# Hyena stage: row-half layout with paired 64-row matmuls, a hand-written order of steps, and exchange DMAs begun by SyncE

## The chip, the cores and the metric

The kernel runs on the 8 NeuronCores of one Trainium2 chip. Each core has a TensorE (PE), a VectorE (DVE), a ScalarE (ACT), a GpSimd (POOL) and a SyncE (SP), which run their own instruction streams and meet at semaphores. The metric is the device time in microseconds of the slowest core. The profile is one execution; its rows are those of core 7, the slowest.

## The reference

One layer of a diffusion backbone on 2048 latent tokens (a grid of 32 rows by 64) and 128 context tokens. The part that the change touches is the Hyena branch: two long convolutions over the whole sequence for 512 channels, each by FFT of twice the length, with filters that come out of a small network.

```python
hy = dwconv1d(hy_in, p['hy_conv_w'], p['hy_conv_b']).astype(jnp.float32)
v, x1, x2 = jnp.split(hy, 3, axis=-1)
k_f = hyena_filter_fft(x.shape[1], ...)          # taps = (h @ w3) * decay, then rfft
z = x1 * fft_long_conv(v, k_f[:, 0], p['hy_bias'][0])
z = x2 * fft_long_conv(z, k_f[:, 1], p['hy_bias'][1])

def fft_long_conv(u, k_f, bias):
    U = jnp.fft.rfft(u, n=2 * L, axis=1)
    y = jnp.fft.irfft(U * k_f[None], n=2 * L, axis=1)[:, :L]
    return y + u * bias
```

## The kernel before

Three stages follow one another: `in_proj` (normalisation, input projection, depthwise convolutions, RG-LRU), `hyena`, and `tail` (output projection and FFN). Each core computes all positions of the Hyena branch and then keeps its own window, so nothing passes between cores. The change is in `hyena` and in the layout that `in_proj` hands to it.

**Tiles and turns.** 512 channels are four tiles (`ct`) of 128, and each tile has two convolutions (`order` 0: input `v`, gate x1; `order` 1: input `z`, gate x2, of which only the core's window of 384 positions is wanted). That makes eight turns. In a turn the FFT of 4096 points is done as 64 by 64 with fp32 matmuls. The steps of one turn, each cut into batches `j` that fill one PSUM bank of 512 words:

- `turn_rows` (4 batches of 4 transposes, L1319) brings positions on partitions; ACT evicts to `rows` (L1458).
- `first` (8 batches of one 128x512 matmul, L1325): the first FFT stage. A transposed tile holds 32 grid rows by 4 columns; each of the two `first_t[:, j % 2]` tables uses 64 of the 128 partitions and is zero in the rest. ACT evicts to one of four `sent` slots (L1465).
- An **exchange** through DRAM that regroups frequencies: `first_send` (ACT issues the DMA, L1449) and, two batches later, `first_fetch` (SP waits until that slot has landed, then issues, L1253). A slot is written again only when its send has landed.
- `second` (8 batches of 4 matmuls, L1333): ACT copies the bank's halves swapped (L1480, L1481), POOL multiplies them by the filter's imaginary part (L1533), DVE multiplies by the real part (L1561) and adds (L1565).
- `back1` (8 batches, L1341; ACT evicts, L1484), `turn_pairs` (8 batches, L1349; ACT, L1496), `back2` (4 batches of 8 matmuls, L1356; DVE adds the bias, L1571; POOL multiplies by the gate into `z`, L1543).
- For the filter of the turn after: `taps` (8 batches, L1366; DVE, L1583), `f_first` (8 batches, L1370; ACT, L1471), an exchange of its own (L1452, L1263), `f_second` (8 batches, L1378; ACT L1489 and L1490, DVE L1590 and L1591).
- Small work: context steps (`ctx_*`, L1386 to L1419) and the late adaLN products (`ada`, L1430, `ada_turn`, L1434), whose weights ACT loads (L1518).

**What sets the order.** Every engine walks through the same list of steps (`each_turn`) and does its part of each, in order, so the list fixes the order on all five engines at once. The list is made by `interleave`, which spreads lists evenly over one another, from `CONV_FIRST`, `CONV_MIDDLE`, `CONV_LAST`, `FILTER_FIRST` and `FILTER_SECOND`. `CONV_CHAIN` is the sequence of convolution batches; batch number n uses PSUM bank n modulo 4 and waits until batch n - 4 is evicted. Filter batches share three banks in the same way.

**Bulk loads** are SP's: gates and the store of `z` at `bulk_middle` (L1223, L1226, L1234), `v` or `decay` and `w3` of the next tile at `bulk_last`, just ahead of `turn_pairs` (L1219, L1215, L1216), and `load_tables` before the first turn (back table 2 MB, gates 1 MB, two adaLN weights; L1266, L1223, L1269).

**The start.** Before turn 0 there is a filter for turn 0 (`FILTER_ONCE`), then `CONV_FIRST` of turn 0 with the first four `f_second`. In `in_proj`, `convolve` makes `v`, x1 (kind "h") and x2 (kind "o") on DVE: one `tensor_scalar` and two `scalar_tensor_tensor` over 2048 positions for an "h" (L657, L661).

Of the kernel before, what the change touches and what calls it, by code (L numbers as in the profile page):

```python
# [13 lines left out]
P = 128  # L14
D_MODEL = 1024
KM = D_MODEL // P
# [139 lines left out]
for _name, _width in (("hidden", POS), ("w3", 2 * P), ("filter_first_table", P), ("v", T), ("first_table", 2 * P),  # L156
# [9 lines left out]
EARLY_LOADED = ["filter", "v", "first_table", "second_table", "ctx_rolled_table", "ctx_back_table", "back1_table", "gates"]  # L166

# [22 lines left out]
def in_proj(nc, sem, d, keep):  # L190


    with ExitStack() as ctx:
# [136 lines left out]
        with nc.Block() as block:  # L330
# [282 lines left out]
            def _(dve):  # L613
# [4 lines left out]
                def ends(t, m, column):  # L618

                    at, own_width = (HALO_LAT, OWN_LAT) if m == LAT else (CTX_AT + HALO_CTX, OWN_CTX)  # L620
                    return t[:, at + column:at + column + (CORES - 1) * own_width + 1:own_width]

                def convolve(n):
# [29 lines left out]
                    for tap in range(first_tap, 4):  # L653
                        for to, at, width in ((0, 0, width_lat), (CTX_AT, PAD_AT_CTX - PAD_AT_LAT, SEQ_CTX)):
                            source, out = padded[:, at + tap:at + tap + width], y[:, to:to + width]
                            if tap == first_tap:
                                last = nc.vector.tensor_scalar(out, source, weight(tap),  # L657
                                                               params[:, cb0 + channel:cb0 + channel + 1],
                                                               ALU.mult, ALU.add)
                            else:  # L660
                                last = nc.vector.scalar_tensor_tensor(out=out, in0=source, scalar=weight(tap), in1=out,  # L661
                                                                      op0=ALU.mult, op1=ALU.add)
# [4 lines left out]
                    for n_back, (column, value, tap) in enumerate(back):  # L667
# [3 lines left out]
                        for m in (LAT, CTX):  # L671
                            count = ends_lat if m == LAT else CORES
                            out = ends(y, m, column)[:, :count]
# [383 lines left out]
def interleave(*lists):  # L1057

    keyed = [((i + 0.5) / len(x), n, i) for n, x in enumerate(lists) for i in range(len(x))]
    return [lists[n][i] for _, n, i in sorted(keyed)]  # L1060


def moved(stages, *names):

    out = []
    for stage, j in stages:
        out.append((stage, j))
        if stage in names:
            out.append((stage + "_send", j))
            if j >= 2:  # L1070
                out.append((stage + "_fetch", j - 2))
            if j == 7:
                out += [(stage + "_fetch", 6), (stage + "_fetch", 7)]
# [3 lines left out]
def one_ahead(producer, consumer):  # L1077

    return [(producer, 0)] + [x for j in range(8) for x in ((producer, j + 1), (consumer, j)) if x[1] < 8]


def numbered(stage, *which):
# [1305 lines left out]
```

## Time and profile before

| | us |
|---|---|
| median of 3 runs | 1445.87 (1444.34 to 1445.96) |
| profiled execution, its time | 1448.91 |
| profiled execution, span of core 7 | 1447.1 |
| spans of the other cores | 1419.0 to 1444.8 |
| `in_proj` until PE starts on the hyena stage | 0 to 531.5 |
| filter for turn 0, and turn 0 | 531.5 to 642.5 |
| turns 1 to 6 (six turns) | 642.5 to 1051.6 |
| turn 7 | 1051.6 to 1117.7 |
| tail | 1117.7 to 1447.1 |

A turn is counted here from its first `turn_rows` on PE to the next turn's. fp32 matmuls appear in the trace as two instructions each, so one `first` batch is "x2" and a batch of four 128x128 matmuls is "x8"; a transpose is one. A piece of the timeline shows the start, the length and what is in it; since matmuls overlap, the time of a batch is read from start to start. "PEclk" is the share of the full TensorE clock (2.4 GHz) that was granted; the other level is 1.2 GHz.

### The profile page before, as it was taken

To read this page: it belongs to the slowest core of one execution; us is meant where nothing else is said; L and a number is where in the kernel's file an instruction comes from. 1 tells how busy PE (TensorE), PEld (TensorE's weight loads), DVE (VectorE), ACT (ScalarE), POOL (GpSimd) and SP (SyncE) were. 2 spreads that over 40 slices of the span, in tenths; PEclk is the share of its full clock that TensorE was granted. 3 is DMA by queue.
4 is the path that set the end of the run, shared out by engine and by line. 5 is a ranking of instruction groups with operands and counts; after the bars stand their busy time and mean duration, and the time that the engine had idled before them with its cause. 6 is when DMAs were issued, how large, how long until landed. Compare 5 with 4: busy or idle time off the path is not lost. (4 is left out here: it accounts for less than half of the span.)

```text
span 1447.1 us, 20910 instructions; the slowest of 8 cores (1419.0 to 1447.1 us)
## 1 busy us (share of the span) xinstructions
PE 1280.0 (88%) x7908; PEld 1078.1 (75%) x7908; DVE 886.0 (61%) x1411; ACT 717.0 (50%) x1266; POOL 409.1 (28%) x376
## 2 busy tenths in 40 slices
PE   5498999999999957699999999999977958999997
PEld 1376777877886755587877788787857847999996
DVE  5687567676767663355454545554533866999843
ACT  4563451453352815366666666565654435554531
POOL 4254322322323310132121202130313466232211
PEclk9689999999999979899999999999988989999998
DMA  8640111111111098748295839475570422444451
GB/s 262 184 134 30 46 62 44 60 55 36 60 55 41 4 251 251 236 145 253 94 255 165 248 98 293 146 201 151 178 217 20 155 73 73 146 146 146 149 194 38
DMA packets 125459, 195.23 MB, mean 135 GB/s; under 512 B 16622, under 2 KB 87662, under 8 KB 121710
## 3 DMA queue, kind: packets, MB, share of 16 engines
q1 hardware_dynamic: 102608, 144.60, 34.0%
q10 hardware_dynamic: 22752, 49.29, 9.9%
q8 instruction: 64, 1.05, 0.3%
q14 instruction: 35, 0.29, 0.1%
HBM read 146.69 MB, written 46.96 MB: 134 GB/s over the span
## 5 line engine op out<-in xcount | busy, mean ns | idle before, releaser
L1533 POOL TENSOR_TENSOR early<-early,home 128x512 f32<-128x512 f32 x64 | 85.5, 1340 | 352.2 <-ACT early L1481 352.2
L1789 PE MATMUL tail_banks<-tail_in_hi,tail_w_split 128*128 128x272 f32 (+1 forms) x656 | 148.8, 317 | 0.8 <-POOL tail_w_split L1957 0.8
L976 PE MATMUL in_banks<-xh_rest,in_w_hi 128*128 128x512 f32 (+2 forms) x384 | 137.9, 359 | 0.0
L976 PE MATMUL in_banks<-xl_rest,in_w_hi 128*128 128x512 f32 (+2 forms) x384 | 135.2, 352 | 0.0
L976 PE MATMUL in_banks<-xh_rest,in_w_lo 128*128 128x512 f32 (+2 forms) x384 | 135.2, 352 | 0.0
L1590 DVE COPY home<-filter_bank 64x512 f32<-64x512 f32 x64 | 44.4, 694 | 132.3 <-PE filter_bank L1378 75.0
L443 ACT ACTIVATE padded<-in_banks 128x384 f32<-128x384 f32 (+1 forms) x80 | 33.8, 466 | 169.0 <-PE in_banks L976 74.7
L1789 PEld LDWEIGHTS tail_banks<-tail_in_hi,tail_w_split 128*128 128x128 f32 x656 | 112.6, 189 | 1.1 <-issue 1.0
L1789 PE MATMUL tail_banks<-tail_in_lo,tail_w_split 128*128 128x272 f32 (+1 forms) x328 | 103.9, 317 | 0.0
L1366 PEld LDWEIGHTS filter_bank<-early 128*128 128x128 f32 x512 | 67.8, 198 | 35.0 <-issue 34.4
L2054 DVE SCALAR_TENSOR_TENSOR ffn_hidden<-grid,tail_early,ffn_hidden 128x256 f32<-128x256 f32 x176 | 87.3, 496 | 7.7 <-ACT grid L1919 2.2
L1583 DVE TENSOR_TENSOR hy_by_channel<-filter_bank,early 128x512 f32<-128x512 f32 x64 | 44.3, 692 | 77.0 <-PE filter_bank L1366 75.5
L1366 PE MATMUL filter_bank<-early 128*128 128x128 f32 x512 | 70.2, 283 | 14.5 <-PEq L330 14.5
L1378 PEld LDWEIGHTS filter_bank<-f_spectrum,early 128*128 128x128 f32 x512 | 65.9, 197 | 21.5 <-issue 19.4
L976 PEld LDWEIGHTS in_banks<-xl_rest,in_w_hi 128*128 128x128 f32 x384 | 72.3, 188 | 8.8
L976 PEld LDWEIGHTS in_banks<-xh_rest,in_w_hi 128*128 128x128 f32 x384 | 72.2, 188 | 8.7
L976 PEld LDWEIGHTS in_banks<-xh_rest,in_w_lo 128*128 128x128 f32 x384 | 72.2, 188 | 8.7
L1333 PE MATMUL conv_bank<-hy_spectrum,early 128*128 128x128 f32 x512 | 70.7, 286 | 6.8 <-DVE hy_spectrum L1561 4.4
L1378 PE MATMUL filter_bank<-f_spectrum,early 128*128 128x128 f32 x512 | 70.4, 283 | 7.1 <-issue 6.4
L1333 PEld LDWEIGHTS conv_bank<-hy_spectrum,early 128*128 128x128 f32 x512 | 64.9, 198 | 15.7 <-issue 9.4
L976 PE MATMUL in_banks<-xh_first,in_w_hi 128*128 128x512 f32 x160 | 69.4, 434 | 7.9 <-POOL in_w_lo L140 4.8
L1471 ACT ACTIVATE f_sent<-filter_bank 128x512 f32<-128x512 f32 x64 | 38.2, 597 | 75.0 <-PE filter_bank L1370 72.7
(251 smaller groups left out, 3295.5 us busy)
## 6 DMA issues: line engine op xcount, KB each, us to landing
swap_f_first_dram<-f_sent ACTq DMA_DIRECT2D x64, 256.0 KB, 5.8
f_spectrum<-swap_f_first_dram SPq DMA_DIRECT2D x64, 256.0 KB, 6.2
swap_first_dram<-hy_sent ACTq DMA_DIRECT2D x64, 256.0 KB, 3.7
hy_spectrum<-swap_first_dram SPq DMA_DIRECT2D x64, 256.0 KB, 5.0
tail_early<-w_up_in SPq DMA_DIRECT2D x29, 512.0 KB, 3.8
in_w_whole<-w_in_in SPq DMA_DIRECT2D x20, 512.0 KB, 3.7
home<-x_rows_in SPq DMA_DIRECT2D x17, 512.0 KB, 7.8
pre_dram<-in_result SPq DMA_DIRECT2D x8, 1088.0 KB, 4.9
```

The lines of the kernel that those rows point to most:

```text
L443: last = nc.scalar.activation(padded[:, to:to + width], bank[:, first:first + width], ACT.Copy)
L976: last = pe.matmul(by_tile(out, b), weight[:, u, k], in_block(first, rest, b, k), start=(k == 0 and j == 0), stop=(k == KM - 1 and j == 2))
L1333: last = pe.matmul(four(bank)[:, q], second_t[:, g], spectrum[:, g], start=True, stop=True)
L1366: last = pe.matmul(four(bank)[:, q], hidden[:, rt * P:rt * P + P], w3[:, f_order(order, turn)], start=True, stop=True)
L1378: last = pe.matmul(four(bank)[:, q], second_t[:, 4 * j + q], f_spectrum[:, 4 * j + q], start=True, stop=True)
L1471: nc.scalar.activation(f_sent[:, j % 4].rearrange("p q c -> p (q c)"), filtered, ACT.Copy).then_inc(out[stage], 1)
L1533: nc.gpsimd.tensor_tensor(swapped[:, j % 2], swapped[:, j % 2], f_im[:, 4 * j:4 * j + 4], ALU.mult).then_inc(cross_ready, 1)
L1583: nc.vector.tensor_tensor(flat4(taps[:, j % 2]), filtered, flat4(decay[:, 4 * j:4 * j + 4]), ALU.mult).then_inc(out[stage], 1)
L1590: nc.vector.tensor_copy(to[64:128], filtered[64:128])
L1789: last = pe.matmul(out, weight[:, slot, i], value(k), start=(first and i == 0 and j == 0), stop=(final and i == tiles - 1 and j == 2))
L2054: last = nc.vector.scalar_tensor_tensor(out=lat, in0=grid[:, f % 2, dy:dy + OWN_LAT // GRID_W, dx:dx + GRID_W], scalar=tap_weight(f, dy, d ...
```

## The change

**Layout.** For kind "h" (`v`, x1) `convolve` now writes the latent positions as two half-grids, [half][row][32 columns] and not [row][64 columns]: each tap is two DVE instructions, one for each half, with runs of 32. A transposed tile of `turn_rows` then holds, in partitions 0 to 63, positions of the left half and, in 64 to 127, those of the right one. `z` of order 0 has this layout; that of order 1 the natural one, so `back2`'s DVE part is two instructions there. The table `back2_t` is permuted to match, `first_table` shrinks from 128x256 to 128x128.

**`first` in pairs.** Batches j - 1 and j are computed together at odd j by two matmuls of 64 rows, one on partitions 0 to 63 and one on 64 to 127, into two banks. There are as many matmuls as before; none has zeros in it. PE does nothing at an even j, and at an odd one waits for both banks.

**Order.** `interleave` and the lists give way to four strings of steps: `START` (filter for turn 0 mixed with the first half of turn 0), `FIRST` (rest of turn 0), `BOTH` (turns 1 to 6), `LAST` (turn 7). A letter is a step: r turn_rows, f first, s second, b back1, p turn_pairs, k back2, t taps, g f_first, h f_second, H f_second of the same turn's filter, a ada, A ada_turn, C context, M0 bulk_middle, M1 bulk_last, L0 load_tables.

**DMA queues.** Both exchanges' sends go from ACT to SP, which issued the fetches already. All bulk loads of the stage and the store of `z` go from SP to ACT, except the tail's early loads.

```diff
+START = in_order("t0 t1 g0 C1 t2 r0 t3 g1 g2 g3 t4 g4 t5 g5 t6 g6 r1 t7 g7 L0 f0 C4 f1 f2 f3 r2 h0 f4 f5 h1 r3 f6 h2 "
+                 "h3 f7 h4 h5 h6 h7")
+FIRST = in_order("C0 t0 g0 t1 C1 M0 g1 C2 t2 t3 t4 g2 g3 t5 a0 g4 t6 s0 A0 s1 g5 t7 s2 b0 s3 a1 s4 b1 A1 s5 g6 b2 s6 "
+                 "g7 s7 b3 a2 b4 b5 b6 b7 A2 a3 p0 p1 p2 p3 A3 p4 h0 M1 p5 k0 h1 k1 h2 p6 p7 C3 k2 h3 C4 k3")
+BOTH = in_order("r0 r1 f0 f1 f2 f3 t0 r2 H4 f4 t1 f5 H5 r3 H6 C0 f6 H7 f7 g0 C1 t2 t3 g1 t4 g2 C2 g3 t5 t6 M0 t7 g4 "
+                 "s0 a0 g5 s1 A0 s2 g6 b0 g7 s3 s4 a1 b1 s5 b2 A1 s6 s7 b3 b4 b5 a2 b6 A2 b7 a3 p0 p1 p2 A3 p3 p4 C3 "
+                 "p5 k0 h0 h1 k1 p6 M1 p7 C4 k2 h2 h3 k3")
+LAST = in_order("r0 r1 f0 f1 f2 f3 H4 r2 f4 f5 H5 r3 f6 f7 H6 H7 C0 C2 a0 A0 a1 M0 s0 s1 A1 s2 b0 s3 a2 s4 b1 s5 b2 "
+                 "A2 s6 s7 b3 b4 a3 b5 b6 A3 b7 p0 p1 p2 C3 p3 p4 p5 k0 k1 p6 p7 k2 k3")
...
             @block.sync
...
+                    elif stage == "first_send":
+                        sp.wait_ge(out["first"], turn * 8 + j + 1)
+                        sp.dma_start(d["swap_first"][j], sent[:, j % 4]).then_inc(sent_done[j % 4], 16)
...
             @block.tensor
             def _(pe):
                 def batch(stage, j, ct, order, turn, f_turn):
+                    if stage == "first" and j % 2 == 0:
+                        return
...
-                        last = pe.matmul(bank, first_t[:, j % 2], rows[:, j // 2 * 4:j // 2 * 4 + 4]
-                                         .rearrange("p s c -> p (s c)"), start=True, stop=True)
+                        for half in range(2):
+                            at = slice(64 * half, 64 * half + 64)
+                            last = pe.matmul((conv_bank[:, (CONV_CHAIN.index((stage, j)) - 1) % 4, :], bank)[half],
+                                             first_t[at, 0], rows[at, j // 2 * 4:j // 2 * 4 + 4]
+                                             .rearrange("p s c -> p (s c)"), start=True, stop=True)
...
             @block.scalar
...
-                    if stage == "first_send":
-                        act.wait_ge(out["first"], turn * 8 + j + 1)
-                        nc.scalar.dma_start(d["swap_first"][j], sent[:, j % 4]).then_inc(sent_done[j % 4], 16)
...
+                    if stage in ("load_tables", "bulk_middle", "bulk_last"):
+                        loads(act, stage, ct, order, turn)
```

PE at the beginning of a turn of order 1, before: `conv_bank<-ident,hy_z` is `turn_rows`, `conv_bank<-early 128x512` is `first`, `f_spectrum` is `f_second`, `filter_bank<-early 128x128` is `taps`.

```order
L1319 MATMUL conv_bank<-ident,hy_z 128x128 x8
L1325 MATMUL conv_bank<-early 128x512
L1378 MATMUL filter_bank<-f_spectrum,early 128x128 x4
L1325 MATMUL conv_bank<-early 128x512
L1319 MATMUL conv_bank<-ident,hy_z 128x128 x4
L1325 MATMUL conv_bank<-early 128x512
L1378 MATMUL filter_bank<-f_spectrum,early 128x128 x4
L1325 MATMUL conv_bank<-early 128x512
L1319 MATMUL conv_bank<-ident,hy_z 128x128 x4
L1378 MATMUL filter_bank<-f_spectrum,early 128x128 x4
L1325 MATMUL conv_bank<-early 128x512 x3
```

The same engine and place in the changed kernel.

```order
L1323 MATMUL conv_bank<-ident,hy_z 128x128 x8
L1331 MATMUL conv_bank<-early 128x512 x4
L1376 MATMUL filter_bank<-early 128x128 x4
L1323 MATMUL conv_bank<-ident,hy_z 128x128 x4
L1388 MATMUL filter_bank<-f_spectrum,early 128x128 x4
L1376 MATMUL filter_bank<-early 128x128 x4
L1331 MATMUL conv_bank<-early 128x512 x2
L1388 MATMUL filter_bank<-f_spectrum,early 128x128 x4
L1323 MATMUL conv_bank<-ident,hy_z 128x128 x4
L1388 MATMUL filter_bank<-f_spectrum,early 128x128 x4
```

The eight matmuls of `first` now stand in three groups (4, 2 and 2), and two `taps` batches have come in between them.

SP in the same part of a turn, before: only the fetches, each behind the landing of its slot.

```order
L1253 DMA hy_spectrum<-swap_first_dram 16x32x128 [waits hy_sent0_done]
L1253 DMA hy_spectrum<-swap_first_dram 16x32x128 [waits hy_sent1_done]
L1253 DMA hy_spectrum<-swap_first_dram 16x32x128 [waits hy_sent2_done]
L1253 DMA hy_spectrum<-swap_first_dram 16x32x128 [waits hy_sent3_done]
L1253 DMA hy_spectrum<-swap_first_dram 16x32x128 [waits hy_sent0_done]
```

SP in the changed kernel, same place.

```order
L1276 DMA swap_first_dram<-hy_sent 128x512 [waits first_out] x3
L1260 DMA hy_spectrum<-swap_first_dram 16x32x128 [waits hy_sent0_done]
L1276 DMA swap_first_dram<-hy_sent 128x512 [waits first_out]
L1260 DMA hy_spectrum<-swap_first_dram 16x32x128 [waits hy_sent1_done]
L1276 DMA swap_first_dram<-hy_sent 128x512 [waits first_out]
L1260 DMA hy_spectrum<-swap_first_dram 16x32x128 [waits hy_sent2_done]
```

From the fourth send on, a send stands behind a fetch that waits for an earlier send to land.

ACT before turn 0, before: evictions of `f_first` and of `first`, each with its send.

```order
L1471 ACTIVATE f_sent<-filter_bank 128x512
L1452 DMA swap_f_first_dram<-f_sent 128x512
L1458 ACTIVATE early<-conv_bank 128x512 x2
L1465 ACTIVATE hy_sent<-conv_bank 128x512
L1449 DMA swap_first_dram<-hy_sent 128x512
```

ACT in the changed kernel, same place.

```order
L1477 ACTIVATE f_sent<-filter_bank 128x512
L1238 DMA early<-back_table_in 128x4096
L1209 DMA early<-pre_dram 128x2176
L1241 DMA early<-w_ada_late_in 128x1024
L1241 DMA wada_late<-w_ada_late_in 128x1024
L1471 ACTIVATE hy_sent<-conv_bank 128x512
```

The four loads of `load_tables` have moved from SP, where they stood behind the eight fetches of `first`, to ACT ahead of the first eviction of `first`.

## Rows read from the trace of the kernel before

**Rows 1.** Windows: start:end, length, busy of PE, PEld, DVE, ACT, POOL, PEclk, DMA, GB/s.

```profile
531.50:642.50 111.00, 89.49 (x616) 72.84 (x617) 46.39 (x78) 52.10 (x96) 14.31 (x11) 0.90 0.75 229
642.50:1051.60 409.10, 386.69 (x2961) 323.77 (x2960) 203.57 (x355) 252.94 (x474) 82.82 (x72) 0.97 0.63 186
1051.60:1117.70 66.10, 52.00 (x371) 45.06 (x369) 20.25 (x42) 32.63 (x62) 15.03 (x13) 0.82 0.40 123
```

**Rows 2.** Windows: the four parts of turn 3.

```profile
780.50:794.10 13.60, 12.59 (x66) 8.37 (x65) 4.82 (x7) 10.29 (x21) 1.28 (x1) 1.00 0.46 138
794.10:809.30 15.20, 14.56 (x105) 11.21 (x104) 7.60 (x17) 6.45 (x12) 0.00 (x0) 1.00 0.87 260
809.30:829.20 19.90, 18.72 (x170) 16.62 (x168) 12.64 (x19) 15.29 (x27) 10.48 (x8) 1.00 0.95 275
829.20:848.80 19.60, 18.82 (x161) 18.34 (x160) 8.00 (x17) 10.12 (x19) 1.56 (x4) 0.90 0.09 31
```

**Rows 3.** Timeline of PE in turn 3: start us, us, what, idle before.

```profile
783.48 1.05 PE L1378 MATMUL filter_bank<-f_spectrum,early 128*128 128x128 f32 x8
784.37 1.02 PE L1325 MATMUL conv_bank<-early 128*128 128x512 f32 x2
785.23 0.61 PE L1319 MATMUL conv_bank<-ident,hy_z 128*128 128x128 f32 x4
785.67 1.02 PE L1325 MATMUL conv_bank<-early 128*128 128x512 f32 x2
...
833.76 1.85 PE L1356 MATMUL conv_bank<-back_table,hy_spectrum 128*128 128x12 f32 x16
835.47 1.14 PE L1378 MATMUL filter_bank<-f_spectrum,early 128*128 128x128 f32 x8
```

**Rows 4.** Timeline of PE: matmuls of 32 columns in four column groups (`ada`).

```profile
749.73 0.64 PE L1430 MATMUL ctx_bank<-wada_late,act_c 128*32 128x128 f32 x16
750.30 1.16 PE L1341 MATMUL conv_bank<-early,hy_spectrum 128*128 128x128 f32 x8
```

**Rows 5.** Timeline of ACT: an eviction behind a send; turn 7, eviction of the last `first`.

```profile
788.45 0.59 ACT L1489 ACTIVATE home<-filter_bank 64x512 f32<-64x512 f32 x1 [0.40 <-ACT hy_sent L1465]
...
1067.85 0.60 ACT L1465 ACTIVATE hy_sent<-conv_bank 128x512 f32<-128x512 f32 x1
```

**Rows 6.** The page, DMA issues: destination, queue, count, KB each, median us to landing.

```profile
swap_first_dram<-hy_sent ACTq DMA_DIRECT2D x64, 256.0 KB, 3.7
hy_spectrum<-swap_first_dram SPq DMA_DIRECT2D x64, 256.0 KB, 5.0
```

**Rows 7.** Line L1219, the load of `v`: issue to landing.

```profile
DMA to landing us min/median/max: 6.5/6.7/8.0
```

**Rows 8.** Line L1215, the load of `decay`: issue to landing.

```profile
DMA to landing us min/median/max: 9.9/13.4/15.6
```

**Rows 9.** Timeline of PE before and in turn 0: two waits.

```profile
563.19 2.05 PE L1378 MATMUL filter_bank<-f_spectrum,early 128*128 128x128 f32 x8 [6.44 <-issue]
...
598.92 1.08 PE L1430 MATMUL ctx_bank<-early,act_c 128*32 128x128 f32 x16 [10.15 <-DMA early<-w_ada_late_in]
```

**Rows 10.** Windows: the stretch before the first `f_second`.

```profile
545.50:563.20 17.70, 10.23 (x43) 5.50 (x41) 1.38 (x2) 7.55 (x13) 0.00 (x0) 0.95 1.04 301
```

**Rows 11.** Timeline of SP at `load_tables`.

```profile
576.75 3.34 SPq L1269 DMA_DIRECT2D early<-w_ada_late_in  x1
```

**Rows 12.** Timeline of PE in turn 7: the last `first` and the first `second`.

```profile
1064.39 1.02 PE L1325 MATMUL conv_bank<-early 128*128 128x512 f32 x2
...
1078.60 6.25 PE L1333 MATMUL conv_bank<-hy_spectrum,early 128*128 128x128 f32 x32 [2.41 <-DMA hy_spectrum<-swap_first_dram]
```

**Rows 13.** Timeline of DVE: the last convolution of `in_proj`.

```profile
519.37 1.60 DVE L657 TENSOR_SCALAR in_result<-padded,params 128x2048 f32<-128x2048 f32 x2
521.00 5.26 DVE L661 SCALAR_TENSOR_TENSOR in_result<-padded,params,in_result 128x2048 f32<-128x2048 f32 x4
```

**Rows 14.** Timeline of PE: its first instruction of the hyena stage.

```profile
531.49 3.75 PE L1366 MATMUL filter_bank<-early 128*128 128x128 f32 x16 [14.50 <-PEq L330]
```

More of the change, by code:

```diff
@@ L1054, in _ @@
                     unit(n)
-def interleave(*lists):
-    keyed = [((i + 0.5) / len(x), n, i) for n, x in enumerate(lists) for i in range(len(x))]
-    return [lists[n][i] for _, n, i in sorted(keyed)]
+FETCH_LAG = 2
 def moved(stages, *names):
@@ L1121, with in_order @@
-EARLY_SECOND = 4
+STEPS = {"r": "turn_rows", "f": "first", "s": "second", "b": "back1", "p": "turn_pairs", "k": "back2", "t": "taps", "g": "f_first",
+         "h": "f_second", "H": "f_second_late", "a": "ada", "A": "ada_turn"}
+OTHERS = {"C0": "ctx_turn", "C1": "ctx_taps", "C2": "ctx_forward", "C3": "ctx_back", "C4": "ctx_filter", "M0": "bulk_middle",
+          "M1": "bulk_last", "L0": "load_tables"}
+def in_order(text):
+    return moved([(OTHERS[q], 0) if q in OTHERS else (STEPS[q[0]], int(q[1:])) for q in text.split()], "first", "f_first")
@@ L1122 @@
+LAST = in_order("r0 r1 f0 f1 f2 f3 H4 r2 f4 f5 H5 r3 f6 f7 H6 H7 C0 C2 a0 A0 a1 M0 s0 s1 A1 s2 b0 s3 a2 s4 b1 s5 b2 "
+                 "A2 s6 s7 b3 b4 a3 b5 b6 A3 b7 p0 p1 p2 C3 p3 p4 p5 k0 k1 p6 p7 k2 k3")
+CONV_CHAIN = [q for q in BOTH if q[0] in ("turn_rows", "first", "second", "back1", "turn_pairs", "back2")]
+for _turn in (START + FIRST, LAST):
+    assert CONV_CHAIN == [q for q in _turn if q in CONV_CHAIN]
 SLOT_ROWS = [j % 2 * 4 + j // 2 for j in range(8)]
@@ new lines, in loads @@
+            def loads(engine, stage, ct, order, turn):
+                if stage == "load_tables":
+                    engine.dma_start(back1_t[:], d["back1_table"]).then_inc(back1_loaded, 16)
+                    load_gates(engine, 0, 0)
+                    for c in range(2):
+                        engine.dma_start(wada[c][:], d["w_ada_late"][c]).then_inc(ada_loaded[c], 16)
+                elif stage == "bulk_middle" and turn:
+                    wait_for_turn(engine, turn - 1)
+                    if order == 0:
+                        store_z(engine, ct - 1)
+                    load_gates(engine, ct, order)
+                elif stage == "bulk_last" and ct + 1 < CT:
+                    if order == 1:
+                        load_v(engine, ct + 1)
+                    else:
+                        engine.wait_ge(out["taps"], ct * 16 + 16)
+                        engine.wait_ge(out["ctx_taps"], ct * 2 + 2)
+                        load_filter_inputs(engine, ct + 1)
@@ L1297, in batch @@
                         bank = conv_bank[:, at % 4, :]
+                        assert stage != "first" or CONV_CHAIN[at - 1] == ("first", j - 1)
+                        if stage == "first" and at >= 5:
+                            before, jb = CONV_CHAIN[at - 5]
+                            pe.wait_ge(out[before], turn * BATCHES[before] + jb + 1)
+                        elif stage == "first" and turn:
+                            pe.wait_ge(biased, turn * 4 - 4 + at)
                         if at >= 4:
```

207 lines of the change are left out of this document (89 added, 118 removed).

## The prediction

> **What bounds the kernel now.** I read the windows first: they say how long each stretch is and how busy each engine is in it. The hyena stage takes 586 us of the span in three kinds of stretch [rows 1]: 111.0 us for the filter of turn 0 and turn 0, 409.1 us for turns 1 to 6 (68.2 each), 66.1 for turn 7. In the six middle turns PE is busy 386.7 of 409.1 us, against 253 for ACT and 204 for DVE: PE's queue is the bound there. In turn 7 it is busy 52.0 of 66.1 and in the first stretch 89.5 of 111.0: these are bound by transfers too.
>
> Then the timeline of PE, for the price of a batch, from start to start in a saturated stretch [rows 3]: 0.89 us for four 128x128 matmuls (second, back1, taps, f_second), 0.86 for a `first` or `f_first`, 0.44 for four transposes, 1.71 for a `back2`; an `ada` is 0.57 [rows 4]. A middle turn holds 32 x 0.89 + 16 x 0.86 + 12 x 0.44 + 4 x 1.71 + 4 x 0.57 = 28.5 + 13.8 + 5.3 + 6.8 + 2.3 = 56.7, and 29 small instructions of context and ada_turn at 0.11 (0.89 / 8), 3.0 as my estimate: 59.7. So of 68.2 some 8.5 us are waits and stretches at a lower clock. The parts of turn 3 show where [rows 2]: the first part (13.6) is saturated but for a start-up wait; second/back1 takes 19.9 for 17.4 of matmuls; the last part 19.6 for about 16, with a granted clock of 0.90. The DMA share in these parts is 0.46, 0.87, 0.95 and 0.09: exchanges and bulk loads pile up in the middle and the end is empty.
>
> **Term 1, row pairs.** The number of `first` matmuls stays. The gain is only there if the two of a pair, on different 64 rows, run at the same time. No row shows row pairs. The nearest are the column groups of `ada`: 16 instructions of 128 columns would take 16 x 0.11 = 1.8 us in series and take 0.57 [rows 4], so tiles of the array do overlap, nearly fourfold (0.45 would be perfect). I take a pair as the price of one: 4 x 0.86 = 3.4 us a turn saved of 6.9. Against that stand three groups a turn, each with a change of tile shape before and behind; the excess of `ada` over 0.45 is 0.12, and I double it for the way in: 3 x 0.24 = 0.7. Net 2.7 us a turn; the bounds are a gain of 3.4 (free) and a loss of 0.7 (no overlap). `first` heads the first part of the turn, where ACT's evictions come to 4 x 0.59 + 8 x 0.59 + 8 x 0.59 = 11.8 us while PE needs about 11; PE may run on into `taps`, so I keep the gain.
>
> The Trainium skill (TensorEngine Tiling (Array Packing), Key Properties) says that tiles work in parallel but that changing the tiling mode drains TensorE. The ada row agrees with the first half; no run here yet shows a drain by itself. If a drain cost a weight load and a matmul's latency, as an estimate half a batch of four, 0.45 [rows 3], six of them would take 2.7 us a turn and eat the gain: that is a rival below.
>
> **Term 2, sends to SP, loads to ACT.** Each send holds ACT 0.40 us [rows 5]; 16 a turn, 6.4 us of ACT, go. ACT gets two to four bulk issues a turn, 0.5 to 0.9 each. In turn 7 the last `first` is on PE at 1064.39 [rows 12] and leaves ACT only at 1068.45 [rows 5]: 2.6 us of backlog beyond the matmul (0.86) and the eviction (0.6). The relief shortens the way from f7 on PE to `second`. SP pays: sends 3 to 7 each wait behind a fetch, that is for the landing of the send three before. With a send at 3.7 us and a fetch at 5.0 [rows 6], sends 3 to 7 leave at about 4, 5, 6, 9 and 11 us after the first eviction. The four slots impose nearly the same (eviction 4 waits for landing 0), so little is lost; send 7 lands at 15, its fetch at 20. In front of `second` PE now has f7, then 5 f_first, 6 taps and two context steps: 0.9 + 4.3 + 5.3 + 0.9 = 11.4 us; before the stretch from f7 to `second` was 15 [rows 2]. In turn 7, with nothing in between, f7 to `second` took 14.2 us, of which 2.6 was that backlog [rows 12]. So 11.6 against 11.4: `second` waits between 0 and 3 us a turn; I take 1.
>
> **Term 3, the new order in a middle turn.** `second` and `back1` are spread wider: at least four batches lie between a second and its back1, and the way between them over ACT, POOL and DVE is what PE waited for. Of the 2.5 us lost in this part I take 1.5 back. Bulk loads move to the end of the turn, where DMA stood at 0.09. This has a price: `v` (even turns) is issued behind the seventh turn_pairs, and PE has p7, C4, two back2 and two f_second, 6.5 us, before `turn_rows` wants it, against 6.5 to 8.0 us of landing [rows 7]; `decay` and `w3` (turns 3 and 5) are wanted some 9.5 us later, against 9.9 to 15.6 [rows 8], measured amid exchanges that are no longer there. Wait 0.5 to 4 us in five turns; I take 0.7 on the mean. With the wait of term 2 the waits of a turn go from 8.5 to about 8.5 - 1.5 + 1 + 0.7 - 1.5 (ACT's relief at the turn's start and end, and a better clock there) = 7.2. A turn is then 59.7 - 2.7 + 7.2 = 64.2, a gain of 4.0; six turns 24. Bounds: 0 and 7 a turn.
>
> **Term 4, start and turn 0.** Two waits stand out [rows 9]. PE waited 6.44 us for the filter's exchange, with the DMA engines full at 301 GB/s over the whole stretch [rows 10]. The new START puts `load_tables`, 4.2 MB, into just that stretch, and holds sends back on SP: the first f_second comes 2 to 6 us later, I take 4. [...] In exchange the weights of `ada`, asked for some 25 us earlier, are there, and 10.15 us go. The second/back1 gain adds 1. Sum: a gain of 7, bounds 1 and 13.
>
> **Term 5, turn 7.** The exchange is bare here, so everything that brings f7 forward counts: PE pairs 2 to 3 us, ACT without sends 3. From the first turn_rows (1051.6) to `second` (1078.6) [rows 1, 12] it took 27 us; by term 2's steps it is about 3 + 20 = 23, less 0 to 2. A gain of 4, and 2 for the wider order behind: 6, bounds 0 and 9.
>
> **Term 6, in_proj.** Eight "h" units get three more DVE instructions each, and runs of 32. PE is the bound there, so six units are hidden. The last two are not: PE stands idle 14.5 us at the end of the stage [rows 14] while DVE finishes. Their taps take 1.6 + 5.26 us [rows 13]; three more instructions cost 0.1 each, and if the tensor_scalar (twice as fast as the others) lost its rate, 1.1 more. Loss 0.5 to 3 for both, I take 1.
>
> **Sum.** 24 + 7 + 6 - 1 = 36 us. From the span of 1447.1 that is 1411.1; the execution's own time was 1.8 above its span (1412.9) and 3.0 above the median of the runs, so 1410.
>
> **Rivals.**
> - *The pairs bring nothing.* They run one after the other, or the change of tile shape costs what they save. The six middle turns give back 2.7 to 3.4 each and turn 7 as much: 17 to 23 us, so 1427 to 1433. For it: no row shows row pairs. Against: the column groups.
> - *The exchange becomes the bound (slower).* SP is one queue: a send waits for the landing three before, f_first's sends wait for the last fetch of `first`, and ACT's fourth f_first eviction then blocks the swap copies of `second`. If a send lands after 6 us and not 3.7, send 7 leaves 3 us later, lands 2 later and its fetch 1 to 2 later: `second` is 6 to 7 late in seven turns, 42 to 49 us, against a gain of 36: 1450 to 1460. It decides from a wait of 5 us ahead of `second`. For it: the DMA share of 0.87 to 0.95 mid-turn. Against: bulk loads have left that stretch.
> - *More is won.* Half of the 8.5 us of waits goes: 60 to 61 a turn, 1384 to 1390. For it: the last part of the turn has 3.5 us of slack at a low clock.
>
> **How the numbers follow.** Forecast case (1395 to 1426) 0.60; pairs bring nothing 0.14; exchange-bound 0.13; more is won 0.13. The range 1389 to 1440 leaves out the third and half of the fourth. A measurement of this kernel tells about 0.2%, 3 us, from no change. Faster by more: 0.60 + 0.13 + nearly all of 0.14, and a little of it and of the third fall within: faster 0.83, same 0.05, slower 0.12.
>
> **What would show it.** Term 1: groups of four `first` instructions on 64 rows lasting about 0.9 us, eight about 1.75; if 1.75 and 3.5, the rival. Term 2: a wait of `second` on the fetch of 0 to 3 us a turn; over 5 is the second rival. Term 3: middle turns of 64 us, waits of turn_rows on `v` under 2 us. Term 4: no wait of `ada` on its weights in turn 0, and the first f_second near 567. Term 5: turn 7 at 60. Term 6: the hyena stage beginning within 3 us of 531.5. The prediction is wrong most easily in the two small waits that I took at 1 and 0.7 us a turn, since each counts six times.

## Result, and the profile after

The changed kernel takes 1433.97 us (median of 4 runs, 1431.49 to 1436.66), the kernel before 1445.91 in the same comparison: ratio 0.9919, 95% interval [0.9899, 0.9939]. The gain is 12 us where 36 were forecast. The profiled execution took 1433.35; its slowest core is now core 2, with a span of 1431.5. Some executions of the kernels below ran at a lowered clock on part of the cores, so a time with a ratio stands only where there are undisturbed executions of both kernels, e6 to e12 are read by their stretches alone, and a number of cores names those whose clock was not lowered.

The windows of that core, which answer to [rows 1] (same columns; [rows 1] are of core 7, the slowest before):

```profile
533.90:655.70 121.80, 92.40 (x617) 75.38 (x618) 45.53 (x77) 52.56 (x101) 14.52 (x11) 0.85 0.71 209
655.70:1043.20 387.50, 364.27 (x2960) 309.46 (x2960) 209.13 (x366) 248.52 (x475) 83.81 (x72) 0.98 0.66 196
1043.20:1104.40 61.20, 49.75 (x371) 44.29 (x370) 21.29 (x44) 30.89 (x58) 14.31 (x12) 0.83 0.42 133
```

From the slowest core before to the slowest after, turns 1 to 6 went from 409.1 to 387.5 us and turn 7 from 66.1 to 61.2. The steps of START and turn 0 grew from 111.0 to 121.8, although PE is busy there hardly longer (92.4 against 89.5): the new time is waiting. Cores differ by 20 us, so what follows goes by means over the cores of the profiled executions. They are read from PE's timeline on each core: the first `taps` (the stage begins), the first `f_second`, the first `turn_rows` of each turn, the last `back2`.

| us, mean of 8 cores | before | after | forecast of the difference |
|---|---|---|---|
| stage begins | 529.0 | 533.7 (+4.7) | +1 |
| to the first f_second | 31.5 | 46.7 (+15.2) | +4 |
| from there to turn 1 | 74.5 | 69.7 (-4.8) | -11 |
| turns 1 to 6 | 405.7 | 382.5 (-23.2) | -24 |
| turn 7 | 64.7 | 58.7 (-6.0) | -6 |
| rest of the span | 329.5 | 328.1 (-1.4) | 0 |
| span | 1435.0 | 1419.5 (-15.5) | -36 |

The place of the loss, in PE's timeline on core 2 (start, us, what, idle before and what ended it); it answers to [rows 9]:

```profile
560.48 1.99 PE L1331 MATMUL conv_bank<-early 64*128 64x512 f32 x8
563.26 0.72 PE L1323 MATMUL conv_bank<-ident,early 128*128 128x128 f32 x4 [0.79 <-ACT hy_sent L1471]
582.19 2.05 PE L1388 MATMUL filter_bank<-f_spectrum,early 128*128 128x128 f32 x8 [18.22 <-issue]
```

PE waits 18.22 us for the filter's exchange, 18.1 on the mean of the cores against 5.4 before. What stands beside it on ACT's queue and on SP's:

```profile
559.70 0.39 ACTq L1238 DMA_DIRECT2D early<-back_table_in  x1
560.13 0.45 ACTq L1209 DMA_DIRECT2D early<-pre_dram  x1
560.61 0.45 ACTq L1241 DMA_DIRECT2D early<-w_ada_late_in  x1
561.09 1.20 ACTq L1241 DMA_DIRECT2D wada_late<-w_ada_late_in  x1
```

```profile
560.32 0.32 SPq L1279 DMA_DIRECT2D swap_f_first_dram<-f_sent  x1
560.68 12.48 SPq L1270 DMA_DIRECT2D f_spectrum<-swap_f_first_dram  x3
573.21 3.50 SPq L1276 DMA_DIRECT2D swap_first_dram<-hy_sent  x3
```

The 4.2 MB of `load_tables` start at 559.7; the last send of `f_first` leaves 0.6 us behind them, it lands 12.3 us after its issue, at 572.6, and only then does SP begin the last of the three fetches. The first sends of `first` stand behind them on SP, at 573.2. Three causes were possible: the bytes of the tables, SP's queue, or the order itself.

### The profile page after: what moved, and what is told of

Read it like the earlier page. It is cut to its first block and busy times, and to the rows that moved or that the text cites. A ratio compares the mean times of both kernels' runs of the same rounds, so it can differ in the third digit from the quotient of the medians.

```text
span 1431.5 us, 20926 instructions; the slowest of 8 cores (1410.1 to 1431.5 us)
## 1 busy us (share of the span) xinstructions
PE 1257.0 (88%) x7908; PEld 1064.2 (74%) x7908; DVE 896.9 (63%) x1451; ACT 711.0 (50%) x1266; POOL 406.5 (28%) x376
## 5 line engine op out<-in xcount | busy, mean ns | idle before, releaser
L1342 PE MATMUL conv_bank<-hy_spectrum,early 128*128 128x128 f32 x512 | 72.4, 293 | 21.0 <-DMA hy_spectrum<-swap_first_dram 15.3
L1388 PEld LDWEIGHTS filter_bank<-f_spectrum,early 128*128 128x128 f32 x512 | 63.8, 199 | 31.4 <-issue 29.0
L1376 PEld LDWEIGHTS filter_bank<-early 128*128 128x128 f32 x512 | 64.7, 199 | 30.0 <-issue 24.5
L1376 PE MATMUL filter_bank<-early 128*128 128x128 f32 x512 | 68.1, 285 | 15.3 <-PEq L333 14.5
```

The source lines that it names most:

```text
L1342: last = pe.matmul(four(bank)[:, q], second_t[:, g], spectrum[:, g], start=True, stop=True)
L1376: last = pe.matmul(four(bank)[:, q], hidden[:, rt * P:rt * P + P], w3[:, f_order(order, turn)], start=True, stop=True)
L1388: last = pe.matmul(four(bank)[:, q], second_t[:, 4 * j + q], f_spectrum[:, 4 * j + q], start=True, stop=True)
```

## The experiments

**Where the tables are loaded.** Three kernels on this, the third with half the bytes.

```
e1:  START ... g7 L0 f0 ... f7 h4 ...   ->  ... g7 f0 ... f7 L0 h4 ...
e5:  L0 out of START;  FIRST: C0 t0 g0 t1 C1 L0 M0 g1 ...
     and inside it: first ada weight, back1's table, gates, second weight
e15: only back1's table left at L0, the rest at e5's place
```

> The changed kernel with one edit: load_tables (4.2 MB: back1's table, the gates, two weights of ada) stands behind the last `first` of START, where the kernel before had it, and no longer ahead of the first `first`. In the changed kernel PE waits 16 to 18 us for the first f_second (at 576 to 582, 558 to 563 before), and turn 1 begins at 650.1 on the mean of the cores against 635.0 before. Theory A (the tables share the DMA engines with the filter's exchange and delay it): the wait falls to 5 to 9 us, the first f_second stands at 565 to 570, a wait of some 2 to 8 us for the tables or for ada's weights comes back in turn 0, turn 1 begins near 642, and the time falls by 6 to 10 us, to 1424 to 1428. Theory B (SP's queue, in which sends stand behind fetches that wait for landings, delays the exchange): the wait stays at 14 us or more, and the time is within 2 us of 1434, or longer by the weights' wait. Theory C (the new order of steps itself, or a later end of in_proj): nothing changes either, and e3 doesn't help.

Measured: 1429.12 us, ratio 0.9851 [0.980, 0.9902]. PE's wait for the first f_second fell to 5.2 us on the mean, and its start from 580.4 to 565.1; but turn 1 began only 7.7 us earlier, at 642.4. Counted from the stage's beginning the first f_second stands at 31.8 us, against 31.5 in the kernel before, so neither SP's sends nor the new order is needed to explain its delay. The rest reappears at the first `second` of every core (4.4 to 6.4 us, none in the changed kernel), here on core 4:

```profile
563.22 2.05 PE L1388 MATMUL filter_bank<-f_spectrum,early 128*128 128x128 f32 x8 [6.16 <-issue]
...
598.17 2.05 PE L1342 MATMUL conv_bank<-hy_spectrum,early 128*128 128x128 f32 x8 [4.54 <-DMA hy_spectrum<-swap_first_dram]
```

SP's timeline of the same core says why: the last three fetches of `first` are now the ones that wait for landings.

```profile
576.32 0.32 SPq L1276 DMA_DIRECT2D swap_first_dram<-hy_sent  x1
576.68 15.30 SPq L1260 DMA_DIRECT2D hy_spectrum<-swap_first_dram  x3
```

Theory A holds, and the rest of its gain is lost because the tables now delay the exchange of `first`.

> The changed kernel with load_tables moved behind both exchanges of START: ScalarE begins it in turn 0 behind the second taps, with the first weight of ada first, then back1's table, the gates and the second weight. With the tables behind the last `first` the filter's exchange came 15 us earlier, but turn 1 only 7.7 (642.4 on the mean): the tables now ran beside the exchange of `first`, whose last fetches landed at 592 on core 4, and `second` waited 4.5 us. Theory A (the 14 us of bulk transfer delay whichever exchange they run beside): here neither exchange is hit, first f_second stays at 565, `second` waits under 1.5 us, and turn 1 begins at 637 to 640, the time is 1422 to 1427; a wait of ada or back1 for its table of 0 to 4 us may come. Rival: the 4.5 us only move to the table's user (back1 or ada waits 4 us or more), turn 1 begins at 642 and the time is 1429.

Measured: 1421.47 us (1418.71 to 1424.55, 4 runs). The first f_second stands at 563.7, turn 1 at 634.7, a little better than forecast: no wait of `second` on the exchange in turn 0 is left on any core, and the tables' users wait 2.0 us at most. The place of this one bulk load was worth 15 us of the start of turn 1 (650.1 to 634.7).

> A measure by halves: of load_tables' 4.2 MB only back1's table (2.1 MB) stays in START, ahead of the first `first`; gates and the weights of ada are begun in turn 0. Wait of PE for the first f_second, mean of the cores: about 18 us with 4.2 MB in START, 5 with none. Theory A (the filter's exchange waits for bytes ahead of it on the DMA engines): the wait stands about halfway, 10 to 13 us, the first f_second at 571 to 573, and turn 1 begins at 642 to 646. Theory B (a fixed cost of ScalarE's or SyncE's queue): as with all or with nothing.

Measured: 1427.85 us, ratio 0.987 [0.9843, 0.9896]. On core 2:

```profile
571.63 2.05 PE L1389 MATMUL filter_bank<-f_spectrum,early 128*128 128x128 f32 x8 [13.14 <-issue]
```

Means over the cores of PE's wait: 5.2 us with nothing, 13.0 with 2.1 MB, 18.1 with 4.2 MB. PE begins to wait somewhat later with all of it (28.7 us into the stage, 26.0 with half), so the wait itself is not even in the bytes; the place of the first f_second is: 31.8, 39.0 and 46.7 us into the stage, 7.2 for the first half and 7.7 for the second. The stretch of the changed kernel's core 2 from the exchange's start to the first f_second moved 282 GB/s (last two columns: share of the DMA engines, GB/s), by which 2.1 MB take 7.4 us, as an estimate:

```profile
539.00:582.20 43.20, 19.79 (x90) 12.67 (x89) 4.48 (x7) 9.05 (x20) 0.00 (x0) 0.76 0.93 282
```

So the delay goes by the bytes that the DMA engines move, and is not a fixed cost of a queue.

**Sends of START on ACT.** `first_send` and `f_first_send` of START begun by ScalarE, alone and with the tables late.

> The changed kernel with one edit: the 8 sends of f_first and the 8 of first that lie in START are begun by ScalarE, as before, and all later ones by SyncE. Theory A: the wait of the first f_second stays at 14 us or more and the time is within 2 us of 1434. Theory B: the sends of f_first leave as soon as they are evicted, the first f_second stands some 8 us earlier, and the time falls by 6 to 10 us, to 1424 to 1428. Theory C: no change.

Measured: 1436.68 us, ratio 0.9908 [0.9883, 0.9933]; the first f_second at 581.4, no earlier than in the changed kernel (580.4). Theory B falls.

> Both edits: load_tables late, and the sends of START begun by ScalarE. Theory A: as with the tables late alone, 1424 to 1428, the sends add under 2 us. Theory B: as with the sends alone. If both causes count, their gains add up: turn 1 begins near 635, the time is 1415 to 1420. Theory C: 1432 or more.

Measured: 1425.09 us, ratio 0.9823 [0.9767, 0.9879], turn 1 at 641.8 against 642.4 with the tables alone. The sends add nothing that can be told; my 1415 to 1420 for both needed a part for B.

**The split convolution.** `if kind == "h" and to == 0` is never true, so the values are not in the order that the hyena stage reads.

> The changed kernel without the split of in_proj's convolution: 'h' rows are written in one piece as before, so the values lie in another order than the hyena stage reads them, and the output isn't the reference's; every later instruction is the same. It prices my sixth term. The hyena stage began at 529.0 on the mean of the cores before and 533.7 after, of which I had forecast 1. In the trace each 'h' channel holds VectorE 0.43 us longer (1.59 + 8.98 before, 1.78 + 9.22 after) and the last channel begins 4.6 us later than before, 3.5 of it gained over the 16 channels. If the split is the cause and nothing hides it, the hyena stage begins at 529 to 530.5 and the time falls 3 to 4 us, to 1430. If PE's queue bounds in_proj and hides six of the eight, the later start is from something else, and it begins at 533 and the time is within 1.5 us of 1434.

Measured: the stage begins at 529.3 (533.7 with the split): the split costs 4.4 us. In the middle of in_proj, core 7, DVE's timeline has for one "h" channel of the kernel before, and then of the changed kernel:

```profile
269.77 1.59 DVE L657 TENSOR_SCALAR in_result<-padded,params 128x2048 f32<-128x2048 f32 x2
271.40 8.98 DVE L661 SCALAR_TENSOR_TENSOR in_result<-padded,params,in_result 128x2048 f32<-128x2048 f32 x4
```

```profile
269.76 1.78 DVE L668 TENSOR_SCALAR in_result<-padded,params 128x1024 f32<-128x1024 f32 x3
271.57 9.22 DVE L672 SCALAR_TENSOR_TENSOR in_result<-padded,params,in_result 128x1024 f32<-128x1024 f32 x6
```

0.19 + 0.24 = 0.43 us a channel, 3.4 for eight. None of it is hidden: on the mean of the cores the last convolution begins at 522.4 in the changed kernel and at 518.5 without the split, and the lag has grown all along the stage. This is so although PE is busy 101.6 us of the 104 from 230 to 334 in the kernel before on that core. The 1.0 us between 3.4 and 4.4 I haven't followed.

**The pairs.** Both matmuls of a pair read all 128 rows, one after the other, so each sum holds both halves: `at = slice(0, P)`.

> The changed kernel with both matmuls of each `first` pair reading all 128 rows, one after the other, as before (the sum then holds both halves of the rows, so the output isn't the reference's; counts, sizes and order of everything are the same). It prices the pairs alone: my first term says 2.7 us a turn net, 19 us in seven turns and up to 2 in START, so 1434 + 19 to 21 = 1453 to 1455 if PE's queue bounds all of them. The traces show 2.9 a turn less on PE. If in the first part of a turn ScalarE's evictions and not PE set the pace, less comes back: 5 to 12 us, 1439 to 1446.

Measured: turns 1 to 6 take 394.1 us, turn 7 60.5, turn 1 begins at 649.0; the spans are 11.9 us longer on the mean, which is the second case. The pairs give 1.9 us a turn in the six, 1.8 in turn 7, nothing in START. On PE itself they save more. In the changed kernel on core 2:

```profile
657.26 1.99 PE L1331 MATMUL conv_bank<-early 64*128 64x512 f32 x8 [0.43 <-ACT early L1464]
659.18 1.16 PE L1376 MATMUL filter_bank<-early 128*128 128x128 f32 x8
...
662.50 1.13 PE L1331 MATMUL conv_bank<-early 64*128 64x512 f32 x4
663.56 1.16 PE L1388 MATMUL filter_bank<-f_spectrum,early 128*128 128x128 f32 x8
```

and without pairs, same core:

```profile
658.83 1.88 PE L1331 MATMUL conv_bank<-early 128*128 128x512 f32 x4
660.54 1.05 PE L1388 MATMUL filter_bank<-f_spectrum,early 128*128 128x128 f32 x8
```

Four instructions, which are two matmuls, take 1.06 us from start to start in pairs and 1.71 without; eight take 1.92 in pairs. With three groups a turn that is (1.71 - 1.06) x 2 + (3.42 - 1.92) = 2.8 us less. Of this 1.9 comes back. Of the other 0.9 a turn about 0.5 is `second` waiting for its fetches, 3.3 us in six turns against 0.1 without pairs; the rest I haven't followed. It isn't a wait of `first` for ACT's `rows`, which is as long in both kernels (2.6 us in six turns).

**One part alone, and the parts crossed.** The order of steps of the kernel before was put into the changed kernel (e8), the queues of before into the changed kernel (e4: the sends; e10: the sends and the bulk loads), and both (e11, which is the kernel before with pairs and split only).

> The changed kernel with every send of both exchanges begun by ScalarE again (bulk loads too stay on ScalarE, SyncE has the fetches alone). It prices the move of the sends. My second term said that SyncE's queue makes `second` wait about 1 us a turn more and that ScalarE's relief of 6.4 us a turn gives 1.5 a turn and 3 in turn 7: by that this kernel is slower by about 0.5 x 6 + 3 = 6 us, 1440, plus or minus what START gives. If the move is a loss in the turns (a send behind a fetch delays the exchange), it is faster than 1434 and middle turns fall below 63.7 us on the mean. If ScalarE's time was never late, it equals the kernel with only START's sends moved back.

> The changed kernel with the queues of the kernel before (all sends on ScalarE, bulk loads and the store on SyncE); pairs and the new order stay. With the sends alone moved back middle turns took 65.9 us and turn 7 64.2 (63.7 and 58.8 in the changed kernel). Theory F (what the move of the queues gives is ScalarE's 6.4 us a turn of sends): bulk loads on SyncE take 1 to 2 us a turn off ScalarE, so middle turns of 65 us and a turn 7 of 64; the tables on SyncE stand behind the last fetch of f_first, so that the first f_second stands at 565 to 570; 1430 to 1438. Rival G: bulk loads on SyncE wait there for fetches, and the fetches behind them are late: middle turns of 67 us or more, 1440 or more.

> The changed kernel with the order of steps of the kernel before, in START too (row pairs, SyncE's sends and ScalarE's bulk loads stay). It prices the order. My third and fourth terms gave to the order itself: 1.5 us a turn for the wider second/back1, less 0.7 for waits on v and decay, plus 1 for the clock at the end: about 1.8 a turn, 11 us in six turns, 3 in turns 0 and 7. START's old order puts the tables behind the last `first` and so gives back some 8 us. By that this kernel is at 1434 + 14 - 8 = 1440. If the queue moves alone carry the gain of the middle turns (then they are 64 us here too), it is at 1424 to 1430. If bulk loads on ScalarE in the middle of the turn hold its evictions, worse than 1450.

> The kernel before with the row pairs and what they need (the split convolution, the order of z) alone: order of steps and queues are those of before. The changed kernel without pairs took 1.9 us a turn more on the mean; the split costs 4.4. If the pairs are worth the same in the old order: middle turns of 65.7 (67.6 before), 1446 + 4.4 - 13 = 1437. If they need the new order (in the old one ScalarE with its sends sets the pace of the turn's first part), middle turns stay within 0.7 of 67.6 and the time is 1446 to 1450, slower than before. Together with the old order and the new queues (middle turns of 74 us, at a lower clock) it also says what the queues alone do in the old order: the difference of the two.

| kernel | order | queues | pairs | turns 1-6 | turn 7 | cores |
|---|---|---|---|---|---|---|
| before | old | old | no | 405.7 | 64.7 | 8 |
| e11 | old | old | yes | 409.1 | 65.3 | 4 |
| e8 | old | new | yes | 411.8 | | 1 |
| e10 | new | old | yes | 386.0 | 63.7 | 6 |
| e4 | new | sends old | yes | 389.9 | 64.2 | 6 |
| e7 | new | new | no | 394.1 | 60.5 | 8 |
| after | new | new | yes | 382.5 | 58.7 | 8 |

e4 alone has a ratio: 1444.34 us, 0.999 [0.9951, 1.003], 10 us slower than the changed kernel, where I had expected 6. e8 took 1504.96 to 1527.36 us, against an expectation of 1440, and e10 1442.92 to 1475.98, against 1430 to 1438, and neither time can be compared with the others. For e10 middle turns of 64.3 and a turn 7 of 63.7 are what theory F gave (65, 64), and on those six cores the first f_second stands at 568.2 (565 to 570). For e11 the second case came true in the middle turns, 68.2 us (within 0.7 of 67.6). The table says three things.

Pairs in the old order give nothing: of the 2.8 us a turn that they save on PE, 1.9 are idle time of PE again (35.0 us in e11's six turns, 23.8 before). ACT has evictions and sends in one queue, and PE's wait for ACT's `home` ahead of `f_first` grew from 5.1 to 13.7 us in six turns (PE, then ACT, core 4 of e11):

```profile
719.60 1.10 PE L1431 MATMUL filter_bank<-hy_by_channel,early 128*128 128x512 f32 x2 [2.43 <-ACT home L1551]
```

```profile
717.03 0.60 ACT L1526 ACTIVATE hy_sent<-conv_bank 128x512 f32<-128x512 f32 x1 [0.47 <-ACT hy_sent L1526]
717.66 0.61 ACTq L1510 DMA_DIRECT2D swap_first_dram<-hy_sent  x1
```

Order and pairs carry the middle turns together. With the old queues the order takes them from 409.1 to 386.0, pairs being there; order and queues without pairs give 11.6 (405.7 to 394.1), and the pairs then 11.6 more. So neither has a price of its own. The new queues add 3.5 us in the middle turns and 5.0 in turn 7. The 3.5 is a difference: from e10's six cores to the changed kernel the odd turns fall from 64.3 to 61.2 us and the even ones rise from 64.4 to 66.3.

In the old order the new queues gain nothing: 411.8 us on e8's one core, 407.5 to 410.7 on the four of e11. In e8 the steps of `f_first` follow `first` at once. On SP its sends then stand behind the last fetches of `first`, and the waits of PE, over turns 2 and 3 of core 2 (us, times, longest), show what this does:

```profile
715.50 8.44 SPq L1309 DMA_DIRECT2D hy_spectrum<-swap_first_dram  x3
723.98 1.74 SPq L1328 DMA_DIRECT2D swap_f_first_dram<-f_sent  x3
```

```profile
PE filter_bank L1425 <- ACT f_sent L1526: 11.6, 2, 6.9
```

ACT finds no free place in `f_sent`, and PE waits 6.9 us for it. That is the mechanism of my second rival. In the new order four of the `f_first` stand behind the taps and beside `second`, after the fetches; that this is what saves its odd turns is read from the order, no run has tried it alone.

**The even turns.** The changed kernel's odd turns take 61.2 us, the even ones 66.3. Turns 2 and 3 of its core 0 (columns as in [rows 1]):

```profile
706.57:772.62 66.05, 62.41 (x495) 53.75 (x495) 35.52 (x61) 41.76 (x80) 14.54 (x12) 0.95 0.71 209
772.62:833.63 61.01, 59.55 (x495) 50.85 (x495) 34.84 (x63) 41.30 (x79) 13.12 (x12) 1.00 0.69 202
```

On the mean PE idles 2.6 us more in an even turn, and is busy 2.4 us longer at a granted clock of 0.96 against 1.00. In an even turn `bulk_middle` carries the store of z and the gates, 1.3 MB by the page's sizes (192, 9 and 1088 KB; the 2.2 MB of my expectation are wrong), in an odd one 0.2 MB. ACT's and SP's timelines of e5 on core 4:

```profile
712.09 0.59 ACT L1477 ACTIVATE f_sent<-filter_bank 128x512 f32<-128x512 f32 x1
...
717.40 0.82 ACTq L1220 DMA_DIRECT2D mixed_dram<-hy_z  x2
718.24 1.00 ACTq L1209 DMA_DIRECT2D early<-pre_dram  x1
725.02 0.60 ACT L1477 ACTIVATE f_sent<-filter_bank 128x512 f32<-128x512 f32 x1 [7.09 <-DMA swap_f_first_dram<-f_sent]
```

```profile
712.58 4.59 SPq L1260 DMA_DIRECT2D hy_spectrum<-swap_first_dram  x3
717.21 2.08 SPq L1279 DMA_DIRECT2D swap_f_first_dram<-f_sent  x3
```

The last eviction waits 7.09 us for a send to land, and the swap copies of `second` stand behind it. That send was evicted by 712.7; SP began it 4.5 us later, behind three fetches of `first`, and it took 7.7 us to land. The first part is the second rival's mechanism, the second runs beside the bulk transfer. The edit moves one step, and with it only the bulk transfer:

```
-... t5 t6 M0 t7 g4 "   "s0 a0 g5 s1 A0 s2 g6 b0 g7 s3 ...
+... t5 t6 t7 g4 "      "s0 a0 g5 s1 A0 s2 g6 b0 g7 M0 s3 ...
```

> The kernel with the tables in turn 0 (its even turns take 66.9 us, the odd ones 61.3) with one more edit: bulk_middle (gates and, in even turns, the store of z, 2.2 MB together) is begun behind the last f_first of the turn and not between its fourth and fifth. In an even turn of that kernel ScalarE begins the store and the gates at 717.4, and its next eviction into f_sent waits 7.1 us for a send of f_first to land; the swap copies of the first two `second` batches stand behind it, and PE waits. Theory D (the bulk transfer slows the sends of f_first, and the slot's wait holds ScalarE): the wait falls under 3 us, the even turns to 62 to 64 us, and the time by 3 x 3 to 3 x 4, to 1409 to 1413. Rival E (the gates and the place of z are then late for ctx_back and back2, or the fetches of f_first late for f_second): the gain is given back at the end of the turn, even turns 66 or more, 1420 to 1425.

> As the kernel with bulk_middle late and the tables in turn 0, and the sends of START begun by ScalarE. With the tables off START, SyncE's queue (the first sends of `first` stand behind the last fetch of f_first) is what is left there. If it costs, turn 1 begins 1 to 2 us earlier and the time is 1 to 2 us below the kernel without this edit. If not, they are equal within 2 us; with the tables late the same edit gave 0.6 us on the start of turn 1.

> The changed kernel with bulk_middle alone begun behind the last f_first; START as in the changed kernel. On undisturbed cores the same edit took even turns from 66.8 to 63.7 us and left odd turns at 61.1 to 61.3, once START's tables had moved. Theory D: the same here, even turns 62 to 64, six middle turns 373 to 377 (382.5 in the changed kernel), 1424 to 1428. If the gain hung on START: even turns 66.

Measured: e9 on four cores even turns of 63.8, e12 on four cores 63.5 (66.9 in e5). e13, on the changed kernel alone: 1427.98 us, ratio 0.9869 [0.9846, 0.9891], even turns 64.2 (66.3), odd 61.2, turns 1 to 6 376.2 (382.5). Theory D holds, with 2.1 us an even turn where I gave it 3 to 4 in e9: part returns as a wait of the early `f_second` on their exchange, 2.6 us a core in six turns, by rival E's mechanism. In e12 the sends of START show nothing that the cores' spread doesn't cover (turn 1 at 634.0 and, in e9, at 632.1, on four cores each).

> The version that the runs point to: tables in turn 0, bulk_middle behind the last f_first, sends of START on ScalarE. On four undisturbed cores its span was 1394.6 on the mean, against 1419.5 for the changed kernel and 1435.0 for the kernel before. Expected: 1404 to 1410, ratio 0.972 to 0.976 to the kernel before. If even turns or START vary more from run to run than the one look shows, 1412 or more.

Measured: 1415.40 us, ratio 0.9788 [0.9758, 0.9818]: 2.1% below the kernel before in the same comparison, 18.6 us below the changed kernel's 1433.97 and the fastest seen, but 5 above the forecast. Turn 1 begins at 637.8 and turns 1 to 6 take 376.7; the four cores of e12 from which I forecast (634.0, 373.7) were better than the mean of eight.

## Why the prediction was wrong, by its own steps

**Term 4, start and turn 0, is the step that failed:** a gain of 7 forecast, a loss of 10.4 measured (106.0 to 116.4). Its first item, "the first f_second comes 2 to 6 us later, I take 4", measured 15.2. I saw the DMA engines full over the stretch [rows 10] and knew the 4.2 MB; the two make, as an estimate, 4.2 MB / 301 GB/s = 14 us, about the measured delay. The exchange waited for the bulk bytes: with them moved away (e1, e5) the first f_second is back at 31.8 and 30.8 us into the stage. I had written a small number instead of dividing. Its second item took 10.15 us from the wait of `ada` [rows 9]; that was core 7's, and over the cores the wait was 5.6. The wait did vanish. The gain behind the first f_second was 4.8 and not 11.

**Term 6, in_proj,** also missed: 4.7 against 1, outside 0.5 to 3. The step was "PE is the bound there, so six units are hidden". e6 shows that none is: 4.4 us come back without the split. The 0.43 a channel was close to what I allowed. The `tensor_scalar` was not twice as fast as the others either: 1.60 us for a pair against 5.26 / 2 = 2.63 [rows 13].

**Term 1, pairs:** right on PE (4.0 us a turn for `first`, forecast 4.2), overstated in what returns: 1.9 a turn, not 2.7. The first rival, pairs that bring nothing, is refuted for this order and true in the old one; its 17 to 23 us should have read 19 to 24, seven times 2.7 to 3.4. The rows also price the change of tile shape: eight instructions take 0.86 us more than four, so a pair costs 0.86 and a group 1.06 - 0.86 = 0.20 beside it, 0.6 a turn, where I had taken 0.7. The Trainium skill (TensorEngine Tiling (Array Packing), Key Properties) states that changing the tiling mode drains TensorE; if these 0.20 us are that drain, which no run here shows, its 0.6 a turn are under a quarter of the 2.7 that I had worked out for the rival.

**Term 2, queues:** `second` waits for its fetches 0.6 us a turn on the mean of the cores, 1 forecast; 15.3 us in seven turns on core 2. Moving the queues is worth 3.5 us in six turns, where relief of 1.5 less a wait of 1 made 3, and 5.0 in turn 7, where I had 3. The 3.5 came by luck: 3.1 a turn won in odd turns, 1.9 lost in even ones. The second rival did not come about in its full size, but its mechanism is there in even turns, where a send of `f_first` stands 4.5 us behind fetches and the bulk transfer then slows its landing, so that ACT waits for a slot (7.09 us in e5).

**Term 3, the order:** turns 1 to 6 gave 23.2 of 24. The sum was right, its parts not all: odd turns gained 6.1, even ones 1.7, because I had written that bulk loads leave the exchange's stretch and overlooked that `bulk_middle` still stood amid the exchange of `f_first`. The split of the gain was wrong too. I gave 16 us to the pairs and 8 to the rest; e7 gives 11.6 to each, and e11 shows that the pairs' part is there only with the new order. That these add up to 24 is luck.

**Term 5, turn 7:** 6.0, as forecast. From its start to `second` on core 2 it is 1067.07 - 1043.22 = 23.9 us, 23 forecast:

```profile
1067.07 3.75 PE L1342 MATMUL conv_bank<-hy_spectrum,early 128*128 128x128 f32 x16 [2.62 <-DMA hy_spectrum<-swap_first_dram]
```

Terms 4 and 6 are off by 21 us on the mean, which is the whole of the miss there (15.5 for 36). The time fell in the range, 1389 to 1440, near its end, and by luck in so far as the middle turns' errors cancelled. Of the signs I had named, "the first f_second near 567" said so at once; "the stage beginning within 3 us of 531.5" hid term 6, as core 7 alone, at 532.5, agrees with it.

## What to carry to other kernels

Moving a bulk load earlier is not free where the DMA engines are full: divide its bytes by the rate of that stretch and charge it to the transfer that is awaited there, then look for the stretch behind the last awaited transfer. A queue with waits in it has to be judged together with the order of steps: sends on SyncE gave 3.5 us in six turns of the new order, 3.1 a turn in odd turns less 1.9 in even ones, and nothing in the old order on the one core that could be read. The pairs paid only once ScalarE was no longer behind. Take a wait from all cores before it goes into a sum.

## What the runs showed of the hardware

Two matmuls on different halves of the array's rows overlap in full (0.86 us for the pair, as for one of 128 rows in [rows 3]), at 0.20 us for a group. And beside the store of z and the gates (1.3 MB, begun at 717.4 in e5) the three 256 KB sends of `f_first` that SP began from 717.2 on took 7.7, 10.6 and 11.7 us to land. The page's median for such sends is 3.9 (`first`) and 6.1 (`f_first`) in the changed kernel, for equal sizes, against 3.7 and 5.8 before:

```profile
swap_f_first_dram<-f_sent SPq DMA_DIRECT2D x64, 256.0 KB, 6.1
f_spectrum<-swap_f_first_dram SPq DMA_DIRECT2D x64, 256.0 KB, 6.0
swap_first_dram<-hy_sent SPq DMA_DIRECT2D x64, 256.0 KB, 3.9
```
